# Page reads issued one by one, with two weight loads between them

## The chip, the core and the metric

The kernel runs on one core of a Trainium2 chip. The metric is the device time of one execution in microseconds. The engines are TensorE (PE, its weight loads are PEld), VectorE (DVE), ScalarE (ACT), GpSimd (POOL) and SyncE (SP), which here only waits on semaphores and issues DMAs. A DMA issued by SyncE goes into that engine's queue and is carried out by 16 DMA engines; its semaphore counts up by 16 when the data has landed.

## The reference

One inference step of a decoder trunk of two layers, for a prompt of 512 tokens and 8 sample tokens, each with 2048 past positions in a paged cache. In each layer one projection of the normalised input gives queries, keys, values, the indexer's queries `qi`, key `ki` and head weights `wi`, and the pooling input. The indexer scores all positions, and attention uses only the best of them:

```python
def indexer_scores(qi, wi, ki, q_pos, k_pos):
    dots = jnp.einsum('bqhd,bld->bqhl', qi, ki) * (IDX_DIM ** -0.5)
    s = jnp.einsum('bqhl,bqh->bql', jax.nn.relu(dots), wi) * (N_IDX_HEADS ** -0.5)
    return jnp.where(k_pos <= q_pos[:, None], s, -jnp.inf)

ki_past = cki[page_table].reshape(B, past, IDX_DIM)      # the stored index pages
sc = indexer_scores(qi, wi, concat([ki_past, ki_new]), q_pos, arange(L))
_, sel = lax.top_k(sc, 256)                              # then attention over sel
```

Attention and a multi-scale pooling mixer feed an output projection; a gated feed-forward block with a short convolution follows. The change concerns how the stored index keys (`cache_idx_k`, 128 pages of 64 x 128 floats, 4 MB per layer) reach the place where they are multiplied.

## The kernel before, in words

Activations lie transposed in on-chip memory, with the model dimension in 8 tiles of 128 partitions and the 520 tokens along the free axis. Weights stream through two slots of one tile `W`. In the input projection a slot takes one weight pair (two tiles of 128 output columns, 1 MB): `load(c)` (L565) issues pair c into slot c % 2 once TensorE has finished the slot's former tiles, which the semaphore `tile_done` tells. Pairs 1 and 2 hold the indexer queries, 3 and 4 the pooling input, 5 and 6 the attention queries.

The order of the work is written out by hand, one instruction list for each engine. SyncE's list is L547 to L681. An engine goes through its list in order, so a wait on SyncE (`wait_alone`, L537) holds up every DMA behind it.

*The index pages.* GpSimd gathers the pages in four parts of 16 of the 64 dimensions (L740 to L746), each 1 MB, into two staging areas `STAGE` that lie in `moR`. SyncE stores each part into a DRAM tensor `pages`, "by slot" (L582 to L588), and reads it back in another layout (`pages_back`, L589): for part q and half g one read of 512 KB goes to the 16 partitions from 64 g + 16 q of `IK` (in `yR`), in runs of 512 bytes, so that the 64 dimensions of the even and of the odd pages lie along the partitions. That makes eight reads a layer. Here they are numbered n = 2 q + g, 0 to 7. Each adds 16 to one semaphore, `pages_in`. Before the change SyncE issues reads 0 to 3, waits for two tiles of TensorE, issues pair 3 (`load(3)`, L599), then reads 4 to 7, waits for four tiles, and issues pair 4 (L602). No read waits for another. After that it issues the six outputs of new keys, values and index keys (L604 to L617) and the loads of pairs 5 to 7 (L618 to L620).

*What uses them.* TensorE multiplies the four indexer-query tiles, then the first pooling tile, from pair 3, with the weight split into an upper and a lower part (`in_parts`, L937): ScalarE rounds the weight (`index_upper`, L1421, recorded at L1330), VectorE makes the rest (`index_lower`, L1817, recorded at L1820), and TensorE waits for that before the product (L975; the products are recorded at L883). Then comes a loop of 24 steps (L1030 to L1056). A step is one dot product of the prompt's indexer (L1040), and two products of a pooling tile (L1049); tile t is 1 for steps 0 to 7, from pair 3, then 2 and 3 from pair 4. Before step 8 stand the page products (`page_products`, L981, recorded at L987): 32 matmuls of 128 x 512 that wait for all eight reads (L982). After step 10 `scores_by_page` (L992) brings the scores into place, and ScalarE copies them (L1505).

VectorE adds up the dot products (L1919). After step 7's it selects the prompt's keys in 16 rounds (L1881, L1888), adds up steps 8 to 10, and starts the search for the 256th score of each sample token at `bits_start` (L1964, first instruction L1967). The search goes on in 17 counts, one after each later step of the loop.

Of the kernel before, what the change touches and what calls it, by code (L numbers as in the profile page):

```python
# [156 lines left out]
PAGE_PARTS = 4  # L157
# [3 lines left out]
def build(nc, A, O, scratch, pages):  # L161
# [28 lines left out]
    with ctx:  # L190
# [197 lines left out]
        pages_out = [Signal(f"pages_out{i}", 16) for i in range(PAGE_PARTS)]  # L388
        pages_in = Signal("pages_in", 16 * 2 * PAGE_PARTS)
# [141 lines left out]
        def wslot(c):  # L531
            return W[:, c % 2, :]
# [4 lines left out]
        def wait_alone(eng, sem, value):  # L537

            eng.wait_ge(sem, value)
            eng.sem_inc(passed[eng.engine].sem, 1)  # L540
# [6 lines left out]
        def _(sp):  # L547
# [16 lines left out]
            def layer(l):  # L564
                def load(c):  # L565

                    if c == 0:
                        dst, src = wslot(0)[:, 0:KD * KVW], A["w_kv"][l]
                    elif c < 7:
                        dst, src = wslot(c)[:, 0:2048], A["w_pairs"][l, c - 1]  # L570
                    elif c == 7:
                        dst, src = wslot(c)[:, 0:512], A["w_pools"][l]
                    else:
                        dst, src = wslot(c)[:, 0:2048], A["w_outs"][l, c - C_WO]
                    sp.dma_start(dst, src).then_inc(w_in_slot[c % 2].sem, 16)
# [6 lines left out]
                for q in range(PAGE_PARTS):  # L582
                    if q == PAGE_PARTS - 1:
# [2 lines left out]
                    wait_alone(sp, *pages_here[q % 2](l, 16 * (q // 2 + 1)))  # L586
                    sp.dma_start(pages[:, q * PART_DIMS * P:(q + 1) * PART_DIMS * P], STAGE[q % 2]
                                 ).then_inc(pages_out[q].sem, 16)  # L588
                def pages_back(parts):  # L589
                    for q in parts:  # L590
                        wait_alone(sp, *pages_out[q](l, 16))
                        for g in range(2):
                            at = 64 * g + PART_DIMS * q
                            sp.dma_start(IK[at:at + PART_DIMS, :, :, :].rearrange("d b j r -> d (b j) r"),  # L594
                                         pages[:, q * PART_DIMS * P:(q + 1) * PART_DIMS * P].rearrange(
                                             "(c g) (d r) -> g d c r", g=2, r=P)[g]).then_inc(pages_in.sem, 16)
                pages_back(range(2))
                wait_alone(sp, *tile_done(l, 2))
                load(3)  # L599
                pages_back(range(2, PAGE_PARTS))  # L600
                wait_alone(sp, *tile_done(l, 4))
                load(4)  # L602

                wait_alone(sp, *nat_ready(l, 1))  # L604
                for t, name in ((0, "prompt"), (4, "sample")):
# [63 lines left out]
            for l in range(DEPTH):  # L669
                layer(l)  # L670
# [1708 lines left out]
```

## Time and profile before

| what | value |
|---|---|
| runs of the kernel, us | 1480.33, 1488.75, 1491.7 (median 1488.75) |
| the profiled execution, us | 1478.28 |
| its span, first to last instruction, us | 1476.5 |
| mean granted TensorE clock | 0.971 of full speed |
| TensorE matmul busy | 1372.5 us, 93% of the span |
| VectorE, ScalarE, GpSimd busy | 815.3, 488.9, 190.6 us |
| DMA traffic | 133.28 MB, mean 90 GB/s |
| chain that ended last, by engine | PE 72%, DVE 12%, DMA 6%, issue 4%, SP's queue 2% |

The profile is of one execution. Times in it are microseconds from the start of the span. Layer 0 fills about the first half and layer 1 the second; the stretch that the change touches is about 43 to 130 in layer 0 and 771 to 855 in layer 1. A row of a timeline merges neighbouring instructions of the same kind (x4), and its bracket gives the idle time of the engine before it and what ended it. "issue" is time in which the engine waited for nothing that the profile shows. PEclk is the granted clock as a share of full speed. The issues of SyncE's DMAs are shown on its queue (SPq); their duration is that of the issue, not of the transfer.

### The profile page before, as it was taken

How to read it: one execution, taken by the hardware profiler on the slowest of the kernel's cores; microseconds unless marked ns; L12 is line 12 of the kernel's file. 1: busy time of each engine (PE TensorE's matmuls, PEld its weight loads, DVE VectorE, ACT ScalarE, POOL GpSimd, SP SyncE). 2: the span in 40 equal slices, each digit the busy share in tenths (PEclk: the TensorE clock that was granted, in tenths of full speed). 3: DMA queues.
4: the chain of work that ended last, by engine and by line, in shares of the span. 5: the costliest groups of instructions: out<-in, count | busy, mean ns of one | idle time of the engine just before them, and what ended most of it. 6: DMA issues, size and time to landing. Idle time of an engine off the chain costs nothing.

```text
span 1476.5 us, 26124 instructions
## 1 busy us (share of the span) xinstructions
PE 1372.5 (93%) x9828; PEld 1215.8 (82%) x9828; DVE 815.3 (55%) x1836; ACT 488.9 (33%) x971; POOL 190.6 (13%) x238
## 2 busy tenths in 40 slices
PE   6989978997999999999996989689989999999997
PEld 4855744697999999999976547458989999999997
DVE  2448787437655665822353587764467555566223
ACT  5212136545322222422351121564442222225221
POOL 1000454005000000000020005620140000000001
PEclk9999978999999999999998999799989999999999
DMA  9970112021222222222269401020212222222231
GB/s 316 234 123 0 36 40 86 1 86 44 101 86 99 85 91 94 88 109 79 81 252 159 91 3 70 23 68 8 99 53 100 86 92 93 85 93 97 87 113 59
DMA packets 51940, 133.28 MB, mean 90 GB/s; under 512 B 6559, under 2 KB 29951, under 8 KB 44783
## 3 DMA queue, kind: packets, MB, share of 16 engines
q1 hardware_dynamic: 49039, 119.52, 27.2%
q0 software_dynamic: 2816, 12.62, 2.5%
q8 instruction: 54, 0.88, 0.3%
q14 instruction: 31, 0.25, 0.1%
HBM read 119.94 MB, written 12.82 MB: 90 GB/s over the span
## 4 chain that ended last, share of the span: by engine, by line
PE 72%; DVE 12%; DMA 6%; issue 4%; SPq 2%; ACT 2%; POOL 1%; DVEq 0%; POOLq 0%; ACTq 0%
PE ps L883 56%; DMA W<-in_w_pairs 3%; PE ps L870 2%; DMA moR<-in_idx_pages,part_of 2%; PE ps L987 2%; PE ps L1049 2%; PE ps L1168 2%; SPq L594 2%; PE ps L1147 1%; DVE moR L1783 1%; DVE SEL L1888 1%; DVE yR L1957 1%; PE ps L1040 1%; DVE SEL L1919 1%; DVE W_r L2151 1%
## 5 line engine op out<-in xcount | busy, mean ns | idle before, releaser
L883 PE MATMUL ps<-moR_r,W_r 128*128 128x260 f32 x1376 | 285.1, 283 | 0.0
L883 PEld LDWEIGHTS ps<-moR_r,W_r 128*128 128x128 f32 x1376 | 215.1, 188 | 0.0
L883 PE MATMUL ps<-hT_r,QZC_r 128*128 128x260 f32 x864 | 178.1, 283 | 0.0
L883 PE MATMUL ps<-moR_r,SQ_r 128*128 128x260 f32 x704 | 147.4, 284 | 1.8 <-DVE W_r L2151 1.8
L883 PE MATMUL ps<-hT_r,SQ_r 128*128 128x260 f32 x704 | 145.8, 281 | 0.0
L883 PE MATMUL ps<-moR_r,QZC_r 128*128 128x260 f32 x672 | 139.3, 284 | 1.1 <-DVE hT_r L2173 0.8
L883 PEld LDWEIGHTS ps<-hT_r,QZC_r 128*128 128x128 f32 x864 | 135.0, 188 | 0.0
L883 PEld LDWEIGHTS ps<-moR_r,SQ_r 128*128 128x128 f32 x704 | 110.8, 189 | 2.2 <-DVE W_r L2151 2.2
L883 PEld LDWEIGHTS ps<-hT_r,SQ_r 128*128 128x128 f32 x704 | 110.5, 188 | 0.0
L2245 DVE TENSOR_TENSOR SEL<-ps,rstd 128x520 f32<-128x520 f32 x44 | 30.8, 699 | 141.6 <-PE ps L883 137.6
L883 PEld LDWEIGHTS ps<-moR_r,QZC_r 128*128 128x128 f32 x672 | 105.3, 189 | 2.3 <-DVE hT_r L2173 2.3
L1330 ACT ACTIVATE QZC_r<-W 128x1024 fp32r<-128x1024 f32 (+1 forms) x64 | 70.2, 1105 | 105.5 <-DMA W<-in_w_vals 62.8
L715 POOL TENSOR_TENSOR xT<-xT,moR 128x260 f32<-128x260 f32 x48 | 43.8, 929 | 463.5 <-DVE moR L1783 463.3
L1699 ACT ACTIVATE SEL<-SEL 128x520 f32<-128x520 f32 x44 | 28.2, 640 | 214.3 <-DVE SEL L2256 214.3
L1330 ACT ACTIVATE SQ_r<-W 128x1024 fp32r<-128x1024 f32 x54 | 56.5, 1054 | 82.3 <-DMA W<-in_w_vals 60.8
L883 PE MATMUL ps<-yR_r,QZC_r 128*128 128x260 f32 x384 | 82.7, 283 | 0.0
L810 POOL COPY QQ<-SEL 128x10 f32 x44 | 9.9, 224 | 471.5 <-DVE SEL L2245 471.5
L883 PE MATMUL ps<-SEL_r,W_r 128*128 128x260 f32 x312 | 68.3, 288 | 0.0
L883 PEld LDWEIGHTS ps<-yR_r,QZC_r 128*128 128x128 f32 x384 | 61.2, 188 | 0.3 <-issue 0.3
L870 PE MATMUL ps<-hT,W 128*128 128x260 f32 x256 | 59.3, 386 | 0.0
L1881 DVE MAX8 M<-SEL 128x8 f32<-128x256 f32 (+2 forms) x96 | 53.7, 559 | 9.9 <-DVE SEL L1888 0.3
L2151 DVE TENSOR_TENSOR W_r<-W,QZC_r 128x1024 fp32r<-128x1024 f32 x44 | 55.5, 1262 | 4.6 <-ACT QZC_r L1330 4.6
(366 smaller groups left out, 3054.7 us busy)
## 6 DMA issues: line engine op xcount, KB each, us to landing
W<-in_w_gates SPq DMA_DIRECT2D x44, 512.0 KB, 3.2
W<-in_w_vals SPq DMA_DIRECT2D x44, 512.0 KB, 3.2
W<-in_w_downs SPq DMA_DIRECT2D x16, 1024.0 KB, 4.9
W<-in_w_pairs SPq DMA_DIRECT2D x12, 1024.0 KB, 7.8
pages_by_slot<-moR SPq DMA_DIRECT2D x8, 1024.0 KB, 5.9
yR<-pages_by_slot SPq DMA_DIRECT2D x16, 512.0 KB, 18.2
W<-in_w_outs SPq DMA_DIRECT2D x8, 1024.0 KB, 4.9
W<-in_w_downs SPq DMA_DIRECT2D x16, 384.0 KB, 5.6
```

The costliest lines, as they stand in the source:

```text
L594: sp.dma_start(IK[at:at + PART_DIMS, :, :, :].rearrange("d b j r -> d (b j) r"), pages[:, q * PART_DIMS * P:(q + 1) * PART_DIMS * P].rearr ...
L715: nc.gpsimd.tensor_tensor(half(xT[:, k, :], f), half(xT[:, k, :], f), half(mo[:, k, :], f), ALU.add).then_inc(x_ready.sem, 1)
L870: last = mm(ps[:, 2 * (g % 2) + f, 0:HT], lhsT(k), rhs[:, k, f * HT:(f + 1) * HT], start=(k == 0), stop=(k == nk - 1))
L883: last = mm(ps[:, banks[f], 0:HT], w(k), half(x(k), f), start=(k == 0 and n == 0), stop=(k == nk - 1 and n == 2))
L987: last = mm(ps[:, 6 + a, :], qM[:, P * b:P * b + P], IK[:, b, 4 * a:4 * a + 4, :].rearrange("p j r -> p (j r)"), start=(b == 0), stop=(b = ...
L1049: last = mm(ps[:, 2 * (t % 2) + f, 0:HT], pair_w(3 + t // 2)[:, k, t % 2 * P:(t % 2 + 1) * P], hT[:, k, f * HT:(f + 1) * HT], start=(k == ...
L1168: last = mm(ps[64 * n:64 * n + 64, 6 + t % 2, j * P:(j + 1) * P], NAT[:, kt, 200 + 64 * n:264 + 64 * n], ART[:, i % 2, kt * P:(kt + 1) * P ...
L1330: return nc.scalar.activation(out, in_, ACT.Copy)
L1699: nc.scalar.activation(GE[:, u, :], CV[:, u, :], ACT.Gelu_apprx_tanh).then_inc(gelu_done.sem, 1)
L1881: st.add(nc.vector.max(M8[:, t - 1, :], left))
L2151: tt(lower_w(u, at.start, at.stop), W[:, u, at], WH[u][:, at], ALU.subtract).then_inc(wlo_ready.sem, 1)
L2245: tt(halves(G[:, u, 2:522]), both(banks[0]), halves(rstd[:, :]), ALU.mult).then_inc(gate_ev.sem, 1)
```

## The change

Reads are now issued one at a time: before every read but the first, SyncE waits until the one before it has landed (`pages_in` at 16 n). The two weight loads move among them: pair 3 is asked for after read 2 instead of read 3, pair 4 after read 4 instead of read 7, each without waiting for the read just issued. The waits for the stored parts (`pages_out`) and for TensorE's tiles stay.

```diff
-                def pages_back(parts):
-                    for q in parts:
-                        wait_alone(sp, *pages_out[q](l, 16))
-                        for g in range(2):
+                def pages_back(reads):
+                    for n in reads:
+                            q, g = divmod(n, 2)
+                            if g == 0:
+                                wait_alone(sp, *pages_out[q](l, 16))
+                            if n:
+                                wait_alone(sp, *pages_in(l, 16 * n))
                             at = 64 * g + PART_DIMS * q
                             sp.dma_start(IK[at:at + PART_DIMS, :, :, :].rearrange("d b j r -> d (b j) r"),
                                          pages[:, q * PART_DIMS * P:(q + 1) * PART_DIMS * P].rearrange(
                                              "(c g) (d r) -> g d c r", g=2, r=P)[g]).then_inc(pages_in.sem, 16)
-                pages_back(range(2))
+                pages_back(range(3))
                 wait_alone(sp, *tile_done(l, 2))
                 load(3)
-                pages_back(range(2, PAGE_PARTS))
+                pages_back(range(3, 5))
                 wait_alone(sp, *tile_done(l, 4))
                 load(4)
+                pages_back(range(5, 2 * PAGE_PARTS))
```

## Rows read from the trace of the kernel before

**Rows 1.** The chain that ended last, layer 0: start us, us, what.

```profile
37.30 5.47 DMA moR<-in_idx_pages,part_of
...
42.84 0.55 SPq L587
...
56.68 20.14 DMA W<-in_w_pairs
...
76.85 1.06 ACT SQ_r L1330
...
77.94 1.24 DVE W_r L1820
```

**Rows 2.** DMA issues by line, whole span: count, KB each, median us to landing.

```profile
W<-in_w_gates SPq DMA_DIRECT2D x44, 512.0 KB, 3.2
...
W<-in_w_downs SPq DMA_DIRECT2D x16, 1024.0 KB, 4.9
...
page_of<-in_page_table SPq DMA_DIRECT2D x1, 0.5 KB, 2.1
```

**Rows 3.** TensorE in order of time: start us, us, line, [idle before].

```profile
71.85 1.11 PE L933 MATMUL ps<-QZC,C 128*128 128x260 f32 x4 [0.88 <-DVE TS L1864]
...
79.31 0.77 PE L883 MATMUL ps<-SEL_r,SQ_r 128*128 128x260 f32 x2 [6.34 <-DVE W_r L1820]
...
101.55 13.90 PE L987 MATMUL ps<-yR 128*128 128x512 f32 x32
...
793.37 1.12 PE L933 MATMUL ps<-QZC,C 128*128 128x260 f32 x4 [0.88 <-DVE TS L1864]
...
805.13 0.77 PE L883 MATMUL ps<-SEL_r,SQ_r 128*128 128x260 f32 x2 [10.65 <-DVE W_r L1820]
...
827.90 2.31 PE L987 MATMUL ps<-yR 128*128 128x512 f32 x5
```

**Rows 4.** Stretches: busy of each engine, PEclk, DMA share, GB/s.

```profile
76.00:77.00 1.00, 0.00 (x0) 0.00 (x0) 0.00 (x0) 0.15 (x1) 0.00 (x0) 0.90 1.22 126
...
77.00:78.00 1.00, 0.00 (x0) 0.00 (x0) 0.06 (x1) 0.91 (x1) 0.00 (x0) 0.50 1.22 132
...
83.00:84.00 1.00, 1.00 (x8) 1.00 (x8) 0.00 (x0) 0.00 (x0) 0.00 (x0) 0.68 1.20 107
...
810.00:811.00 1.00, 1.00 (x8) 0.96 (x6) 0.00 (x0) 0.09 (x1) 0.00 (x0) 0.67 1.23 109
```

**Rows 5.** SyncE's queue in order of time: issue us, us, line.

```profile
43.51 13.07 SPq L594 DMA_DIRECT2D yR<-pages_by_slot  x4
...
75.65 4.11 SPq L594 DMA_DIRECT2D yR<-pages_by_slot  x1
...
771.02 12.30 SPq L594 DMA_DIRECT2D yR<-pages_by_slot  x4
```

**Rows 6.** Single issues: layer 0's first read, its last, layer 1's first.

```profile
yR<-pages_by_slot SPq DMA_DIRECT2D x1, 512.0 KB, 13.6
...
yR<-pages_by_slot SPq DMA_DIRECT2D x1, 512.0 KB, 16.3
...
yR<-pages_by_slot SPq DMA_DIRECT2D x1, 512.0 KB, 12.9
```

**Rows 7.** Stretches of DMA traffic, same columns as rows 4.

```profile
52.50:54.00 1.50, 1.50 (x15) 1.50 (x14) 0.81 (x2) 0.00 (x0) 0.00 (x0) 1.00 1.22 109
...
52.50:57.00 4.50, 4.50 (x38) 4.31 (x38) 0.81 (x2) 1.15 (x5) 0.00 (x0) 1.00 1.23 119
...
797.00:799.00 2.00, 0.00 (x0) 0.00 (x0) 0.00 (x0) 0.00 (x0) 0.00 (x0) 0.50 0.95 379
```

**Rows 8.** VectorE in order of time, layer 0.

```profile
101.73 0.43 DVE L1881 MAX8 M<-SEL 128x8 f32<-128x256 f32 x1 [0.15 <-DVE SEL L1919]
...
121.05 0.29 DVE L1894 TENSOR_SCALAR SEL<-SEL 128x256 f32<-128x256 f32 x1
...
123.62 0.16 DVE L1967 TENSOR_TENSOR yR<-ps,C 128x1 f32<-128x1 f32 x1 [0.29 <-ACT yR L1330]
```

## The prediction

> **What bounds the kernel now.** I read the page first (TensorE is busy 93% of the span), then the chain that ended last, TensorE's idle times, the issues on SyncE's queue with their landing times, and the granted clock by stretch. The chain shows where this change bears: in each layer it passes through the load of weight pair 3, which takes 20.14 us from issue to landing [rows 1], while 1 MB of weights elsewhere lands 4.9 us after its issue and 512 KB 3.2 us [rows 2]. It is late because it stands in one queue behind four page reads. From its landing at 76.83, ScalarE rounds the tile (76.85 to 77.91), VectorE makes the low part (77.94 to 79.18) and TensorE goes on at 79.31 [rows 1, 3]: 2.5 us from landing to work. TensorE's last product before it ended at 71.85 + 1.11 = 72.96 in layer 0 and 794.49 in layer 1, so it sits idle 6.34 and 10.65 us [rows 3]. Its clock falls in that gap: 0.90 of full speed as the mean of 76 to 77, 0.50 from 77, back at about 83.4, which is 4.1 us after work restarts; in layer 1 it is back at about 810.3, 5.2 us after the restart [rows 4]. Work in that time runs at 1.2 instead of 2.4 GHz, so it loses 2.05 and 2.6 us. The two stalls with their slow tails are worth 6.3 + 10.6 + 2.1 + 2.6 = 21.6 us of 1476.5. That is all an earlier pair 3 can give.
>
> The page reads themselves cost nothing now. The last is issued at 75.65 and lands 16.3 us later, at 92.0 [rows 5, 6]; the products that consume them (L987) start at 101.55, with no idle time before them [rows 3]. The slack is 9.5 us in layer 0. It is this slack that the change spends.
>
> **Part 1: reads 1 to 7 wait for the one before.** A read that waits pays its transfer, its fixed time from issue to landing, and SyncE's handover, with nothing of the next beside it. The transfer: while reads alone fill the queue, the core moves 119 GB/s (52.5 to 57), and 109 in its first part, where the first read has just come to the head of the queue [rows 7]. So 512 KB take 4.4 to 4.8 us; I take 4.6. The fixed time: 512 KB in 3.2 and 1 MB in 4.9 us leave 1.5 us at zero bytes, and 0.5 KB takes 2.1 [rows 2]; I take 1.5, since it comes from transfers of this size. The handover: a landing at 42.77 is answered by an issue at 42.84 [rows 1], 0.07 us with one wait; with one or two waits I take 0.2. A lone step is then 6.3 us, between 4.4 + 1.5 + 0.1 = 6.0 and 4.8 + 2.1 + 0.2 = 7.1. The trace of before has no read alone in flight, so this is the unknown of the forecast; that waiting could make a read quicker than its share of the queue is the second rival.
>
> **Part 2: the two loads.** Pair 3 is issued right behind read 2 and pair 4 right behind read 4, and the reads after them (3 and 5) are issued when their predecessor has landed, so each load drains in front of one read. 1 MB takes 2.8 us at the 379 GB/s of 797 to 799 [rows 7], or 3.4 at twice the 1.7 us between the two weight rows; I take 3.1. Reads 3 and 5 pay no fixed time of their own, as the load covers it: a step of 3.1 + 4.6 = 7.7 us (7.2 to 8.2).
>
> **The sum.** Read 0 is issued at 43.51 and 771.02 [rows 5] and lands 13.6 and 12.9 us later [rows 6], at 57.1 and 783.9; nothing before it changes. Reads 1 and 2 land at 63.4 and 69.7. Pair 3 lands at 72.8, 4.0 us earlier than now, TensorE restarts at 75.3 after 2.3 us of idleness, and since the clock lasted 3.9 us into the gap (72.96 to about 76.9) it should not fall there. In layer 1 pair 3 lands at 783.9 + 12.6 + 3.1 = 799.6, TensorE restarts at 802.1, 3.0 us earlier, and the clock falls as before. That is the gain, and it is lost again: read 3 lands at 77.4, read 4 at 83.7, read 5 at 91.4, read 6 at 97.7, read 7 at 104.0, in layer 1 at 830.8 (five lone steps and two of 7.7 make 46.9 us). TensorE reaches the page products at 101.55 - 4.0 - 2.05 = 95.5 and at 824.9, and waits 8.6 and 6.0 us, long enough for its clock to fall. The products start at 104.1 and 830.9 instead of 101.55 and 827.90 [rows 3]: 2.55 and 3.0 us later. They then run at 0.5 for 4 to 5 us, a loss of 2.3 us a layer, the mean of the two seen. Together 2.55 + 3.0 + 4.6 = 10.2 us.
>
> Does the later start reach the end? The next step is VectorE's search for the 256th score. It first selects the prompt's keys from 101.73 to 121.3, which needs no pages, adds up three dot products, and is then idle 0.29 us before L1967, waiting for the page scores [rows 8]. So the pages are on its path already, and VectorE, which begins the selection sooner, will only wait longer. The shift passes on in full.
>
> What else is queued behind SyncE's new waits: the six row outputs and the loads of pairs 5 and later. Outputs would go out at about 98, after read 7's issue, instead of right after pair 4's; nobody waits for them in the layer. Pair 5 is used only after the loop of 24 steps, and pair 4 lands at about 87, before its use in the third tile of the loop that holds the page products. I cost these at nothing.
>
> The profiled execution took 1478.28 us around its span of 1476.5; the sum gives 1488.5, or 0.7% more. The median of the runs shown is 1488.75 (1480.33 to 1491.7), 10.5 above the profiled one. Taken to the median, the same step gives 1499.
>
> The Trainium skill bears on the transfer rate: SBUF — State Buffer, section "Door 1: The DMA port swizzle", says that 16 neighbouring partitions reach only four of the 16 ports, with about 109 GB/s as their limit, and each read here writes 16 partitions. The trace agrees with its 109 GB/s in the stretch where the first read is at the head. By that rate and the page's fixed time of about 2 us ("The DMA setup-cost knee") a lone step would be about 7 us by estimate, and the sum 17 to 18 us; this is the first rival below.
>
> **The rivals.** *A lone read pays the upper prices.* With 4.8 + 2.1 + 0.15 = 7.05 us a step and 7.9 behind a load, the seven steps make 51.05 us, the products start 6.7 and 7.15 us late, and with 4.6 for the clock the kernel loses 18.5 us: 1496.8 against 1478.28, 1507 on the median. For it: the rate of 109 and the 2.1 of the smallest transfer. Against it: 119 GB/s over the longer stretch.
>
> *The other side: reads hinder one another, and alone they are quick.* The DMA share of 1.22 [rows 7] shows packets overlapping on the engines, so part of a read's time may be queueing behind its neighbour. If a lone 512 KB read landed in the 3.2 us of a weight load, pair 3 would land at 66.8 and 793.6, the pages at 83 and 810, before TensorE wants them, and the gain would be 6.3 + 2.05 in layer 0 and 9.0 + 2.6 in layer 1, 20 us: 1458, or 1469 on the median. The point from which it decides is a lone step of 5.3 us: there the later start (57.1 + 5 x 5.3 + 15.4 + 0.1 = 99.1, 2.4 us early) just pays for the slow clock. Against it: the queue moves less, not more, where one read has just come to the front [rows 7].
>
> *Both cancel.* With steps of 5.2 to 5.7 us, earlier start and slow clock come to between -2 and +4 us: 1477 to 1482, on the median about 1490. For it: the fixed time may be shorter behind a warm queue than the weight rows say.
>
> **How the numbers follow.** Forecast (lone step 5.8 to 6.9) 0.55; upper prices 0.20; cancel 0.15; quick reads 0.10. The likeliest gives 1499 on the median, its own range 1493 to 1506. The whole range, 1480 to 1512, takes in the cancelling case and nearly all of the upper prices and leaves out the quick reads; its low end also covers a set of runs like the lowest shown. A measurement of this kernel can tell about 1% from no change. Slower by over 1% means more than 14.9 us: most of the upper prices and a sixth of the forecast, 0.28. Faster by over 1% is the quick reads, 0.10. The rest is 0.62.
>
> **What would show it.** Right: reads 1, 2, 4, 6 and 7 land 6 to 7 us after their issue; pair 3 lands near 73 and 800; TensorE's wait before L883 shrinks to some 2 and 8 us and a new one of 6 to 9 us stands before L987, put down to the page reads; the clock is at 0.5 in the first 4 to 5 us of the page products. Wrong: page reads that land under 5.3 us after issue, no idle time before L987, or a pair 3 that still lands after 76. If L987 starts 2 to 3 us late but L1967 does not, the shift was absorbed by VectorE.

## The result, and the profile after

The changed kernel takes 1495.06 us (median of 20 runs, 1489.85 to 1508.49), the kernel before, on the same chip, 1491.11 (median of 20, 1477.68 to 1499.0). The ratio is 1.0081, with a 95% interval of 1.0052 to 1.011: slower by 0.8%, or 1.0081 x 1491.1 - 1491.1 = 12 us. The forecast was 1499, and 10.2 us more than before. The runs of both kernels fall into two bands some 12 us apart, 12 of the 20 before and 8 of the 20 after in the upper one, so the medians lie only 4 us apart while band against band the change is 12.5 to 13 us slower; this text therefore compares kernels by the ratio, and profiles by distances between two points of one layer.

The profiled execution took 1504.88 us, span 1503.1, mean clock 0.955. On its page, DMA's share of the chain that ended last has grown from 6 to 11%, and the page reads are named there now:

```profile
PE 71%; DMA 11%; DVE 11%; issue 4%; ACT 1%; POOL 1%; SPq 0%; DVEq 0%; POOLq 0%; ACTq 0%
PE ps L887 54%; DMA yR<-pages_by_slot 8%; PE ps L874 3%; PE ps L991 2%; DMA moR<-in_idx_pages,part_of 2%; PE ps L1172 2%; PE ps L1053 2%; PE ps L1044 2%; PE ps L1151 1%; DVE moR L1787 1%; DVE SEL L1892 1%; DVE W_r L2155 1%; PE ps L1161 1%; DVE yR L1961 1%; DVE QQ L2106 1%
```

The chain itself, in layer 0, answers to [rows 1] (start us, us, what). It no longer passes through pair 3, but through all eight reads, one behind the other, into the page products (L987 before, L991 now):

```profile
43.45 13.23 DMA yR<-pages_by_slot
...
56.77 6.53 DMA yR<-pages_by_slot
...
63.38 6.79 DMA yR<-pages_by_slot
...
70.25 7.16 DMA yR<-pages_by_slot
...
77.50 6.55 DMA yR<-pages_by_slot
...
84.14 7.09 DMA yR<-pages_by_slot
...
91.31 6.35 DMA yR<-pages_by_slot
...
97.74 6.94 DMA yR<-pages_by_slot
...
104.73 16.90 PE ps L991 x32
```

A row's start plus its length is the landing; the next read starts 0.08 us on. The rows of 7.16 and 7.09 us are the reads issued behind a load; the other five have a mean of 6.63.

TensorE in order of time answers to [rows 3], L887 being the first product from pair 3 in layer 0 and in layer 1, L991 the page products:

```profile
75.30 0.48 PE L887 MATMUL ps<-SEL_r,SQ_r 128*128 128x260 f32 x2 [2.32 <-DVE W_r L1824]
...
104.73 16.90 PE L991 MATMUL ps<-yR 128*128 128x512 f32 x32 [7.44 <-DMA yR<-pages_by_slot]
...
809.24 0.77 PE L887 MATMUL ps<-SEL_r,SQ_r 128*128 128x260 f32 x2 [7.15 <-DVE W_r L1824]
...
838.75 16.82 PE L991 MATMUL ps<-yR 128*128 128x512 f32 x32 [7.05 <-DMA yR<-pages_by_slot]
```

The idle time for pair 3 went from 6.34 + 10.65 = 17.0 to 9.5 us. A wait of 7.4 and 7.1 us that was not there has come before the page products, and these take 16.9 and 16.8 us where they took 13.90.

The granted clock by stretch, same columns as [rows 4], shows why:

```profile
76.00:77.00 1.00, 1.00 (x9) 1.00 (x8) 0.97 (x2) 0.00 (x0) 0.00 (x0) 0.73 0.16 25
...
79.00:80.00 1.00, 1.00 (x7) 0.97 (x5) 0.00 (x0) 0.00 (x0) 0.00 (x0) 0.56 0.80 185
...
100.00:101.00 1.00, 0.00 (x0) 0.00 (x0) 0.71 (x4) 0.00 (x0) 0.00 (x0) 0.68 1.00 198
...
110.00:111.00 1.00, 1.00 (x3) 0.53 (x2) 0.85 (x3) 0.00 (x0) 0.00 (x0) 0.70 0.00 0
```

It falls to 0.50 within the wait for the pages (0.68 as the mean of 100 to 101) and comes back within 110 to 111, some 6 us after the products have begun. The first two rows are another fall, short, just after TensorE had gone on with pair 3.

VectorE in layer 0 answers to [rows 8]; L1971 is the first instruction of the search (L1967 before):

```profile
123.03 0.62 DVE L1923 SCALAR_TENSOR_TENSOR SEL<-SQ,WI,C 128x384 f32<-128x384 f32 x1 [6.11 <-ACT SQ L1499]
...
129.81 0.16 DVE L1971 TENSOR_TENSOR yR<-ps,C 128x1 f32<-128x1 f32 x1 [2.33 <-ACT yR L1334]
```

The search begins at 129.81 instead of 123.62. Read 0 was issued at 43.45 against 43.51 [rows 5], so this is the change's own delay, 6.2 us; in layer 1, counted from the issue of read 0, it is 6.1.

And SyncE's queue, which answers to [rows 5], has pair 3's issue, pair 4's and the first output's:

```profile
63.80 0.50 SPq L575 DMA_DIRECT2D W<-in_w_pairs  x1
...
77.91 0.50 SPq L575 DMA_DIRECT2D W<-in_w_pairs  x1
...
98.15 0.50 SPq L619 DMA_DIRECT2D out_new_k_prompt<-NAT  x1
```

Both loads land 9.0 us after their issue: pair 3 at 72.8 instead of 76.83 [rows 1], pair 4 at 86.9.

### The profile page after: what moved, and what is told of

The parts are those of the page before. It is cut to its first block, busy times and chain, and to the rows that moved or that the text cites. A ratio compares the mean times of both kernels' runs of the same rounds, so it can differ in the third digit from the quotient of the medians.

```text
span 1503.1 us, 26138 instructions
## 1 busy us (share of the span) xinstructions
PE 1393.9 (93%) x9828; PEld 1225.9 (82%) x9828; DVE 819.0 (54%) x1836; ACT 489.1 (33%) x971; POOL 191.7 (13%) x238
## 4 chain that ended last, share of the span: by engine, by line
PE 71%; DMA 11%; DVE 11%; issue 4%; ACT 1%; POOL 1%; SPq 0%; DVEq 0%; POOLq 0%; ACTq 0%
PE ps L887 54%; DMA yR<-pages_by_slot 8%; PE ps L874 3%; PE ps L991 2%; DMA moR<-in_idx_pages,part_of 2%; PE ps L1172 2%; PE ps L1053 2%; PE ps L1044 2%; PE ps L1151 1%; DVE moR L1787 1%; DVE SEL L1892 1%; DVE W_r L2155 1%; PE ps L1161 1%; DVE yR L1961 1%; DVE QQ L2106 1%
## 5 line engine op out<-in xcount | busy, mean ns | idle before, releaser
L887 PE MATMUL ps<-moR_r,W_r 128*128 128x260 f32 x1376 | 285.1, 283 | 0.0
L887 PEld LDWEIGHTS ps<-moR_r,W_r 128*128 128x128 f32 x1376 | 215.1, 188 | 0.0
L887 PE MATMUL ps<-hT_r,QZC_r 128*128 128x260 f32 x864 | 178.1, 283 | 0.0
L887 PE MATMUL ps<-moR_r,SQ_r 128*128 128x260 f32 x704 | 147.4, 284 | 2.4 <-DVE W_r L2155 2.4
L887 PE MATMUL ps<-hT_r,SQ_r 128*128 128x260 f32 x704 | 145.8, 281 | 0.0
L887 PE MATMUL ps<-moR_r,QZC_r 128*128 128x260 f32 x672 | 139.2, 284 | 1.0 <-DVE hT_r L2177 0.8
L887 PEld LDWEIGHTS ps<-hT_r,QZC_r 128*128 128x128 f32 x864 | 135.0, 188 | 0.0
L887 PEld LDWEIGHTS ps<-moR_r,SQ_r 128*128 128x128 f32 x704 | 110.8, 189 | 2.8 <-DVE W_r L2155 2.8
L887 PEld LDWEIGHTS ps<-hT_r,SQ_r 128*128 128x128 f32 x704 | 110.4, 188 | 0.0
L887 PEld LDWEIGHTS ps<-moR_r,QZC_r 128*128 128x128 f32 x672 | 105.3, 189 | 2.3 <-DVE hT_r L2177 2.3
L887 PE MATMUL ps<-yR_r,QZC_r 128*128 128x260 f32 x384 | 82.7, 283 | 0.0
L887 PE MATMUL ps<-SEL_r,W_r 128*128 128x260 f32 x312 | 68.0, 287 | 0.0
L1053 PEld LDWEIGHTS ps<-hT,W 128*128 128x128 f32 x192 | 36.5, 211 | 36.0 <-issue 30.7
L1053 PE MATMUL ps<-hT,W 128*128 128x260 f32 x192 | 62.6, 454 | 0.0
L887 PEld LDWEIGHTS ps<-yR_r,QZC_r 128*128 128x128 f32 x384 | 61.2, 188 | 0.3 <-issue 0.3
L874 PE MATMUL ps<-hT,W 128*128 128x260 f32 x256 | 61.1, 394 | 0.0
```

The source lines that it names most:

```text
L874: last = mm(ps[:, 2 * (g % 2) + f, 0:HT], lhsT(k), rhs[:, k, f * HT:(f + 1) * HT], start=(k == 0), stop=(k == nk - 1))
L887: last = mm(ps[:, banks[f], 0:HT], w(k), half(x(k), f), start=(k == 0 and n == 0), stop=(k == nk - 1 and n == 2))
L1053: last = mm(ps[:, 2 * (t % 2) + f, 0:HT], pair_w(3 + t // 2)[:, k, t % 2 * P:(t % 2 + 1) * P], hT[:, k, f * HT:(f + 1) * HT], start=(k == ...
```

## The experiments

The theory of the forecast: the reads' waits cost (every lone read pays its fixed time, so the pages come late and TensorE's clock falls while it waits), and the loads' earlier places give a part of it back. Against it stood: the new places of the loads cost, not the waits; the wait is cheap and only the slow clock costs; a lone read pays in its transfer, not in its fixed time.

### The waits taken out, the loads in their new places

```diff
-                            if n:
-                                wait_alone(sp, *pages_in(l, 16 * n))
```

> The change without its seven waits a layer; the loads stay in their new places. Theory W (the waits cost: a lone read pays about 2 us that a queued one hides): the eight reads and two loads drain back to back again, so the last read lands near 95 in layer 0 instead of 104.7, pair 3 lands near 72.5 as in the change, TensorE waits under 1 us before the page products and they take 13.9 us again; 8 to 12 us faster than the kernel before, 20 to 25 faster than the change. Theory P (the new places cost: pair 4 now stands in front of reads 5 to 7): the products still wait 5 us or more and the kernel stays slower than before.

1473.73 us, ratio to the kernel before 0.9935 (0.9894 to 0.9976). TensorE in order of time, the same four places:

```profile
74.64 0.48 PE L885 MATMUL ps<-SEL_r,SQ_r 128*128 128x260 f32 x2 [1.21 <-DVE W_r L1822]
...
95.56 14.00 PE L989 MATMUL ps<-yR 128*128 128x512 f32 x32 [0.45 <-DMA yR<-pages_by_slot]
...
795.34 0.77 PE L885 MATMUL ps<-SEL_r,SQ_r 128*128 128x260 f32 x2 [6.29 <-DVE W_r L1822]
...
818.21 13.90 PE L989 MATMUL ps<-yR 128*128 128x512 f32 x32
```

The wait for the pages is 0.45 us and none, and the products run at full speed. Pair 3 comes no later than in the change (idle 1.21 and 6.29 against 2.32 and 7.15), although nobody holds the reads back. So the loss stands with the waits, some 22 us by the two ratios (0.9935 and 1.0081), and what the change gained, some 10 us, came from the loads' places.

### The waits kept, the loads in their old places

```diff
-                pages_back(range(3))
+                pages_back(range(4))
                 wait_alone(sp, *tile_done(l, 2))
                 load(3)
-                pages_back(range(3, 5))
+                pages_back(range(4, 8))
                 wait_alone(sp, *tile_done(l, 4))
                 load(4)
-                pages_back(range(5, 2 * PAGE_PARTS))
```

> The waits alone: reads one at a time, but pair 3 after read 3 and pair 4 after read 7 as before the change. Theory W: pair 3 lands near 80 instead of 76.8, TensorE waits some 9 us for it and reaches the page products near 104.6, the last read lands near 104, so there is under 2 us of waiting before them and no second slow stretch; about 6 us slower than before. Theory P: the old places bring the old time, within 2 us of the kernel before.

1495.16 us, ratio 1.0104 (1.005 to 1.0157). TensorE:

```profile
83.04 0.77 PE L886 MATMUL ps<-SEL_r,SQ_r 128*128 128x260 f32 x2 [10.04 <-DVE W_r L1823]
...
104.97 13.90 PE L990 MATMUL ps<-yR 128*128 128x512 f32 x32
...
812.04 0.77 PE L886 MATMUL ps<-SEL_r,SQ_r 128*128 128x260 f32 x2 [13.70 <-DVE W_r L1823]
...
834.94 14.00 PE L990 MATMUL ps<-yR 128*128 128x512 f32 x32 [0.18 <-DMA yR<-pages_by_slot]
```

That is some 15 us (7 to 23) where 6 were expected. What its profile shows of the loss stands in another place: TensorE is idle for pair 3 for 10.0 + 13.7 = 23.7 us (17.0 before), 6.7 us more, and by the time it reaches the products the pages are there. About 3 of the 6.7 us, in layer 0, come from read 0, which is issued at 46.56 instead of 43.51, ahead of any wait. The rest of the ratio's loss is not accounted for. In both orders tried with the waits, the one of the two, weights or pages, that is asked for later makes most of the idle time; other orders were not run.

### No waits, pair 3 behind two reads

```diff
-                            if n:
-                                wait_alone(sp, *pages_in(l, 16 * n))
...
-                pages_back(range(3))
+                pages_back(range(2))
                 wait_alone(sp, *tile_done(l, 2))
                 load(3)
-                pages_back(range(3, 5))
+                pages_back(range(2, 2 * PAGE_PARTS))
                 wait_alone(sp, *tile_done(l, 4))
                 load(4)
-                pages_back(range(5, 2 * PAGE_PARTS))
```

> No waits among the reads, and pair 3 asked for after read 1 (two reads in front of it), pair 4 after all reads. If the stall on pair 3 is worth what the sum said (17 us of idleness and 4.7 of slow clock in the two layers) and only the waits spoiled it: pair 3 lands near 67 and 793, TensorE does not wait for it for more than 2 us in either layer, the last read lands near 92 and 820 as before and the products do not wait; 15 to 22 us faster than before. If something else holds the stage (VectorE's selection, or a clock that falls elsewhere): under 8 us faster.

1474.2 us, ratio 0.9924 (0.9881 to 0.9967): some 11 us, less than expected. TensorE's two restarts from pair 3:

```profile
73.18 0.48 PE L884 MATMUL ps<-SEL_r,SQ_r 128*128 128x260 f32 x2 [0.76 <-DVE W_r L1821]
...
794.10 0.48 PE L884 MATMUL ps<-SEL_r,SQ_r 128*128 128x260 f32 x2 [2.12 <-DVE W_r L1821]
```

The mechanism is there in full: 17.0 us of idle time have become 2.9, and the products find their pages (13.90 us in both layers, no wait). From the issue of read 0 to the first gate load this kernel's profile takes 274.1 and 278.3 us, that of before 284.0 and 283.2: together 14.8 us less. Part of the shortfall lies in the profile of before: in a second one, shown below, TensorE is idle for pair 3 for 12.5 us and not 17.0. Other stretches differ by 2 to 3 us between the profiles (read 0 was issued at 45.2 instead of 43.5); where the rest went is not shown. This kernel and the one without waits can't be told apart by their intervals.

### The page wait filled with work

If the slow products come from TensorE's idleness, work that keeps it busy in the wait should bring back their speed, and not their start. Sixteen products that nobody reads stand ahead of the wait for the pages; the second kernel has eight.

```diff
                 def page_products():
-                    pe.wait_ge(*pages_in(l, 16 * 2 * PAGE_PARTS))
                     pe.wait_ge(*w_spread(l, 1))
                     pe.wait_ge(*snew_ready(l, 2))
+                    for _ in range(16):
+                        mm(ps[:, 6, :], ident, hT[:, 0, 0:512], start=True, stop=True)
+                    pe.wait_ge(*pages_in(l, 16 * 2 * PAGE_PARTS))
```

> The change, with 16 products of 128x512 that nobody reads put in front of TensorE's wait for the pages, some 7 us of work in the place of the idle time. If the slow stretch after the wait (16.9 instead of 13.8 us for the page products) comes from the idle time before it: the clock stays at full speed, the products take 13.9 us, they start where they do in the change (104.7), and the kernel is about 6 us faster than the change, 6 slower than before. If it comes from the outputs' traffic that falls into the same stretch, or from the page data: they take 16 us or more still.

1500.72 us, ratio 1.0126 (1.0078 to 1.0175). The filler was mis-sized: each of its products took two passes, 13.9 us in all.

```profile
98.64 13.90 PE L989 MATMUL ps<-hT,C 128*128 128x512 f32 x32
...
112.38 13.90 PE L993 MATMUL ps<-yR 128*128 128x512 f32 x32
```

Counted from the issue of read 0, the products start 5.2 us (layer 0) and 9.4 us (layer 1) later than in the change, since the filler outlasts the wait, but take 13.90 us in both layers. With half the filler:

> The change with 8 unread products in front of the wait for the pages instead of 16: each is two matmul records, so 16 took 13.9 us and held the page products up by 7.7 us; 8 take 7 us, about the length of the idle time. If the slow stretch comes from the idle time alone: the products start within 1 us of where they do in the change, counted from read 0's issue (61.3 and 60.1 us after it), take 13.9 us instead of 16.9, and the kernel comes out 5 to 6 us faster than the change and 5 to 7 slower than before. If the slow stretch costs nothing further down: as the change, 12 us slower than before.

1491.48 us, ratio 1.005 (1.0011 to 1.009). TensorE, layer 0 and layer 1:

```profile
95.29 7.03 PE L989 MATMUL ps<-hT,C 128*128 128x512 f32 x16
...
104.95 15.60 PE L993 MATMUL ps<-yR 128*128 128x512 f32 x32 [2.63 <-DMA yR<-pages_by_slot]
...
841.92 13.90 PE L993 MATMUL ps<-yR 128*128 128x512 f32 x32
```

In layer 1 there is no wait left and the products run at full speed; in layer 0 a wait of 2.63 us is left, and with it 1.7 us of the slow products. The change itself, run beside this one, has a ratio of 1.0069 (below): some 3 us more where 5 to 6 were expected, and the two intervals overlap. In the profiles the search begins 83.0 and 84.1 us after the issue of read 0, against 86.4 and 85.1 in the profile of the change: 4.4 us earlier in the two layers together. The products take 4.2 us less; their starts, 2.1 us earlier in layer 0 and 1.9 us later in layer 1, cancel. Against the second profile of the change, further down, the search gains only 1.7 us. So the slow products come from the idle time before them; that removing them gains the kernel as much as they take too long is likely, but the runs do not settle the amount. The pages' lateness stays.

### What a lone read pays: reads cut in two

Each read is cut into two of 256 KB, and all sixteen go one at a time.

```diff
-                            if n:
-                                wait_alone(sp, *pages_in(l, 16 * n))
...
+                            for h in range(2):
+                                if n or h:
+                                    wait_alone(sp, *pages_in(l, 16 * (2 * n + h)))
+                                sp.dma_start(IK[at:at + PART_DIMS, 4 * h:4 * h + 4, :, :].rearrange("d b j r -> d (b j) r"),
...
```

> The change with every read cut into two of 256 KB, again one at a time: 16 reads a layer. If a lone read is a fixed time plus a transfer (whole ones land 6.3 to 6.9 us after issue, of which about 4.6 is transfer): half reads land 4.1 to 4.5 us after issue, the last one near 121 in layer 0, and the products start about 17 us later than in the change. If a lone read is slow only by its rate (four times 16 partitions at a time): half reads land 3.2 to 3.4 us after issue and the products start where they did.

1524.66 us (two runs), ratio 1.025 (1.0146 to 1.0354). Half reads with nothing beside them take 3.8 to 4.2 us where whole ones take some 6.6; one of them, from the chain that ended last in layer 0:

```profile
62.86 3.82 DMA yR<-pages_by_slot
```

What a read's time is made of can be read from the traffic (same columns as [rows 4]; the last two are the DMA share and GB/s). First read 1 of the change, from its issue to its landing, then this half read:

```profile
56.77:57.67 0.90, 0.90 (x6) 0.78 (x6) 0.00 (x0) 0.90 (x3) 0.00 (x0) 1.00 0.00 0
57.67:62.47 4.80, 4.80 (x42) 4.80 (x41) 3.15 (x4) 0.86 (x1) 0.00 (x0) 1.00 0.84 111
62.47:63.30 0.83, 0.83 (x9) 0.83 (x8) 0.00 (x0) 0.00 (x0) 0.00 (x0) 1.00 0.00 0
```

```profile
62.86:63.76 0.90, 0.90 (x10) 0.90 (x9) 0.00 (x0) 0.00 (x0) 0.00 (x0) 1.00 0.00 0
63.76:65.86 2.10, 2.10 (x16) 1.98 (x15) 0.50 (x1) 0.60 (x1) 0.00 (x0) 1.00 0.57 125
65.86:66.68 0.82, 0.82 (x9) 0.82 (x8) 0.79 (x2) 0.00 (x0) 0.00 (x0) 1.00 0.00 0
```

In both, no byte moves for 0.9 us after the issue and for 0.8 us before the landing: a fixed time of 1.7 us (up to 2.1 in other half reads). The bytes themselves take 4.8 us in the whole read and 2.1 us in the half one. In reads 1 and 6 of both layers of the change, which have nothing beside them, the fixed time is 1.7 to 1.8 us and the transfer 4.5 to 4.8 us, 109 to 117 GB/s. The forecast had 1.5 and 4.6: its transfer holds, its fixed time was too small. (Taking the transfer in proportion to the bytes would give a fixed time of 1.3 us, but the half read moves its bytes at a higher rate than the whole one.) So the rival, that a lone read is slow only by its transfer, has fallen.

The products start 72.9 and 73.1 us after the issue of read 0, against 61.3 and 60.1 in the change, 24.6 us later in the two layers together (some 17 a layer were expected, with half reads of 4.1 to 4.5 us). The ratios, 1.025 and 1.0081, are 1.7% or 25 us apart. That fits a kernel that is late by what the pages are late, but two runs leave some 15 us on either side.

### Two reads in flight

Two semaphores, one for each half of the partitions; a read waits for the one before the last.

```diff
-        pages_in = Signal("pages_in", 16 * 2 * PAGE_PARTS)
+        pages_in = [Signal(f"pages_in{i}", 16 * PAGE_PARTS) for i in range(2)]
...
-                            if n:
-                                wait_alone(sp, *pages_in(l, 16 * n))
+                            if q:
+                                wait_alone(sp, *pages_in[g](l, 16 * q))
...
-                    pe.wait_ge(*pages_in(l, 16 * 2 * PAGE_PARTS))
+                    for i in range(2):
+                        pe.wait_ge(*pages_in[i](l, 16 * PAGE_PARTS))
```

> The change with two reads in flight instead of one: a read waits for the one before the last (one semaphore for the even and one for the odd reads). If the price of a lone read is its fixed time, a second read in the queue hides nearly all of it: reads land 4.4 to 5 us apart, the last near 96 in layer 0, TensorE waits under 2 us for the pages, pair 3 lands near 73 as in the change, and the kernel is 4 to 10 us faster than before, like the one without waits. If reads hurt one another in flight: steps as in the change, and as slow as the change.

1472.66 us, ratio 0.9925 (0.9881 to 0.9969), some 11 us faster than before. TensorE in layer 0:

```profile
75.50 0.48 PE L887 MATMUL ps<-SEL_r,SQ_r 128*128 128x260 f32 x2 [2.74 <-DVE W_r L1825]
...
97.59 13.97 PE L992 MATMUL ps<-yR 128*128 128x512 f32 x32
```

SyncE waits here as well, before six of the eight reads, and the kernel is faster than before. Pair 3 comes as early as in the change (idle 2.74 and 6.51 us), and TensorE does not wait for the pages. One neighbour in the queue is enough to hide the fixed time and the handover: it is not waiting that costs, but an empty queue behind the wait.

### The change and the kernel before, run again

> The change itself, beside the others on one chip. From read 0's issue the products start 61 us later in layer 0 and 60 in layer 1 (58.0 and 56.9 before), the search starts 86 and 85 us later (80.1 and 79.0 before); about 12 us slower than before. Where the profiled execution has no stretch of slow clock in layer 1's search, its span is near 1489 instead of 1503.

1496.84 us, ratio 1.0069 (1.0029 to 1.011). TensorE in layer 0 and layer 1:

```profile
75.51 0.77 PE L887 MATMUL ps<-SEL_r,SQ_r 128*128 128x260 f32 x2 [1.89 <-DVE W_r L1824]
...
105.45 15.64 PE L991 MATMUL ps<-yR 128*128 128x512 f32 x32 [6.83 <-DMA yR<-pages_by_slot]
...
810.78 0.48 PE L887 MATMUL ps<-SEL_r,SQ_r 128*128 128x260 f32 x2 [2.04 <-DVE W_r L1824]
...
840.32 16.83 PE L991 MATMUL ps<-yR 128*128 128x512 f32 x32 [7.58 <-DMA yR<-pages_by_slot]
```

The waits for the pages and the slow products behind them are there again. The sizes move: the idle time for pair 3 in layer 1 is 2.04 us and not 7.15 (TensorE had lost 3.91 us to ScalarE shortly before), and the slow products of layer 0 lose 1.7 us and not 3.0. From the issue of read 0 the products start after 61.6 and 58.3 us, the search after 85.4 and 83.3.

> The kernel before, once more, for its profile alone. Its runs lie in two bands, 1474 to 1485 and 1488 to 1499, those of the change in 1490 to 1497 and 1503 to 1510. If the 12 us between the bands are the slow clock that the change's profiles show through layer 1's search (about 875 to 913) and that stretch has nothing to do with the change, a profile of 1488 or more shows it here too, some 20 us after the page products, and one of 1485 or less does not. If only the change brings it: never here.

One execution of the kernel before took 1478.96 us. It was to show whether a stretch of slow clock that the last section tells of occurs in this kernel too. It had none; since no longer execution of this kernel was profiled, that settles nothing. But it is a second profile of before:

```profile
77.54 0.77 PE L883 MATMUL ps<-SEL_r,SQ_r 128*128 128x260 f32 x2 [4.12 <-DVE W_r L1820]
...
99.33 13.90 PE L987 MATMUL ps<-yR 128*128 128x512 f32 x32
...
803.82 0.77 PE L883 MATMUL ps<-SEL_r,SQ_r 128*128 128x260 f32 x2 [8.39 <-DVE W_r L1820]
...
825.98 13.90 PE L987 MATMUL ps<-yR 128*128 128x512 f32 x32
```

The idle time for pair 3 is 12.5 us here and 17.0 in the first profile. From the issue of read 0 (43.58 and 769.67) the products start after 55.75 and 56.31 us.

## Why the prediction was right

It was right in the sign, the size and the mechanism; two terms, the fixed time of a read and the slow tail, were too small, and one statement on the clock was wrong.

**The lone step.** Forecast 6.3 us (6.0 to 7.1), measured 6.63 + 0.08 = 6.71, in the upper half. The transfer was right, 4.5 to 4.8 us where 4.6 were forecast. The fixed time was too small, 1.5 against 1.7 to 1.8 us in which no byte moves, and the handover is 0.08, not 0.2. A step behind a load takes 7.2, not 7.7. The errors nearly cancel, which is luck: the seven steps make 48.0 us where 46.9 were forecast, and read 7 lands at 104.7 instead of 104.0. The Trainium skill gives a limit of about 109 GB/s for 16 neighbouring partitions (SBUF — State Buffer, "Door 1: The DMA port swizzle"); the whole reads moved 109 to 117, and the half read 125, so here the measurement lies at the limit or above it. The Trainium skill's fixed time of about 2 us ("The DMA setup-cost knee" there) lies about as far above the 1.7 to 1.8 of this case as the 1.5 that I took lies below.

**The gain.** Pair 3 was to land at 72.8 and TensorE to go on at 75.3 after 2.3 us: 72.8, 75.30 and 2.32 were measured, and 7.15 us in layer 1 where the forecast has 7.6.

**The loss.** The waits for the pages were to be 8.6 and 6.0 us; they are 7.44 and 7.05. Counted from the issue of read 0, the products start 3.24 and 3.21 us later than before (2.55 and 3.0 forecast).

**The slow clock, the second mis-sized term.** The products lose 3.00 and 2.92 us, not 2.3. I took the mean of the two tails seen before, in which the clock was back 4.1 and 5.2 us after work restarted; here it took some 6 us. That the loss is the clock's, and the clock's fall the idleness's, is shown by the filled waits: the same products, on the same pages, take 13.90 us where no idle time stands before them.

**The sum.** 3.24 + 3.21 + 3.00 + 2.92 = 12.4 us against 10.2. The ratio gives 12 (8 to 16). The second profiles of both kernels give the same, with other parts: the products start 5.9 and 2.0 us later and lose 1.7 and 2.9, 12.5 in all. Taken crosswise the four profiles give 9.6 and 15.2. So the local sum accounts for the measured loss, to within some 3 us; its closer agreement is not to be leaned on.

**The end.** That the shift passes on in full was right: the search begins 6.2 and 6.1 us late, VectorE waits 6.11 us for the dot products and 2.33 for the page scores, and the selection between hides nothing.

**A step that failed without a price.** In layer 0 the clock was not to fall in the shorter gap. It did, at about 76.5, though only 1.2 us after TensorE had gone on, and was back by 80. It cost nothing, because TensorE then waited for the pages anyway.

**The edits at nothing.** Outputs went out at 98.15 and pair 4 landed at 86.9, as forecast, and nothing in the layer waited for them.

**The rivals.** That lone reads are quick has fallen, and with it that both cancel: a lone step is 6.7 us, against the 5.3 from which the first decides and the 5.2 to 5.7 of the second. The upper prices lay nearer than thought in the step (6.71 against 7.05) but not in the sum.

**What the profile does not give.** Its span is 26.6 us longer than that of before, of which 12.4 us are the terms above. Between the start of layer 1's search and the first products after its loop (L870 before, L874 now) lie another 10 us, which belong to a stretch of slow clock that the last section shows; about 4 us are spread over the rest. A profile is one execution, and the ratio of the runs does not hold these 14 us.

## What to carry to other kernels

A chain of transfers, each asked for when the last has landed, pays the fixed time and the handover at every link (here some 1.8 of 6.7 us); with two in flight the waits cost nothing here that the runs can tell (0.9925, against 0.9935 without waits and 1.0081 one by one). When a late transfer stalls an engine, count the slack of what it is moved ahead of, under the new order: here the pages gave up their 9.5 us of slack and 3 us more, for a stall 4 us shorter. Idle time of TensorE has a second price, the slow work behind it; a load moved so that one gap closes and another opens pays that price again.

## What was unexpected

**A long stretch of slow clock at full work.** In the profile of the changed kernel the clock falls in layer 1's search loop, and stays down for some 38 us (same columns as [rows 4]):

```profile
870.00:875.00 5.00, 4.18 (x15) 2.20 (x15) 3.71 (x22) 1.58 (x5) 0.00 (x0) 1.00 0.01 2
...
880.00:910.00 30.00, 30.00 (x58) 16.60 (x57) 19.39 (x89) 4.91 (x10) 0.00 (x0) 0.50 0.00 1
```

TensorE was busy in all 30 of the 30 us, at 1.2 GHz; just ahead of it there were two waits, of 0.23 and 0.59 us. In the same loop of the kernel before, with 30.14 of 35 us busy, it ran at full speed:

```profile
850.00:885.00 35.00, 30.14 (x102) 15.99 (x100) 28.52 (x143) 8.26 (x18) 1.26 (x1) 1.00 0.00 1
```

It does not come from the page wait: two reads in flight, which is faster than before and has no such wait, shows it as well.

```profile
860.00:890.00 30.00, 30.00 (x59) 17.38 (x59) 19.64 (x86) 4.91 (x10) 0.99 (x1) 0.50 0.03 5
```

The profiles of the half reads and of the change run again have it too; those of the kernel before, of the kernels without waits, of the loads in old places and of the filled waits have not. The four executions that have it were granted 0.942 to 0.958 of full speed on the mean, the seven without it 0.964 to 0.973. Of the 29 runs of the kernel before that were timed beside the change run again, 15 were granted 0.953 to 0.958 and the other 14 at least 0.965. So it is likely that about half of the runs of the kernel before have such a stretch too, and that the change does not bring it; no profile of that kernel shows it, and what sets it off is open.

**A fall after the gap.** In layer 0 of the changed kernel the clock fell 1.2 us after TensorE had gone on from an idle time of 2.32 us, not within it. In the gap of 6.34 us before the change it fell inside [rows 4].
